# ScalarE expands the second inverse of a chunked delta rule, and convolution steps and transposes take other places in the loop

### What is the reference?

```python
qkv = jax.nn.silu(causal_dwconv(qkv, conv_w))          # 4 taps
a_mat = jnp.where(strict, bc[..., :, None] * jnp.einsum('bhncd,bhnsd->bhncs', kc, kc) * decay, 0.0)
sol = lax.linalg.triangular_solve(a_mat + jnp.eye(CHUNK), rhs, left_side=True, lower=True, unit_diagonal=True)
# then one step of the state for each chunk
v_new = u_i - w_i @ S
o_i = q_i @ S + qk_i @ v_new
S = S * gl_i + k_i @ v_new
```

### What does the change do?

GpSimd's `expand` is gone. ScalarE writes `T_` with eight activations, each a block column of 32 for the four heads, scaled by a mask column that now holds -1 in place of 1. The subtraction from the identity is done on the 32-wide rows before the inversion (one small VectorE operation a tile), and the one after it falls away on both engines. ScalarE, TensorE and SyncE take the transposes of the new tokens, `prepare` and the store in another order; `fill` gives 17 pieces ahead of the inverse levels and 6 among them, where it gave 15 and 8. VectorE runs `transposed_bases` ahead of the first convolution steps and the other steps between later stages; `from_state` is split in two. `meanwhile` runs `convolve`, or in the last group four steps of the 31-tap convolution.

```diff
 # SyncE: store_y(it.g - 1) moves behind the eight loads of base_blocks
 # TensorE
@@ inverses
-            inv.after(eng, g, 3)
+            inv.after(eng, g, 2)
...
-            fill(2)
+            fill(1)
             for j in range(2):
                 x_copied.after(eng, g, 5 + j)
                 settle()
                 last_d(j)
-            fill(2)
+            fill(1)
@@ body
             if it.chain:
+                transposes(it)
                 silu_done.after(eng, it.g)
                 prepare(it, 0)
-                transposes(it)
+                prepare(it, 1)
                 if it.y_before:
                     y_transpose(it, it.g - 1, 1)
-                prepare(it, 1)
                 key_value_transposes(it, 0)
                 fill(2)
                 state_products(it, 0)
-                fill(15 if it.fill else 14)
+                fill(17 if it.fill else 16)
 # ScalarE
+        def expand(it):
+            rows_in.after(eng, it.g)
+            vhat_full.after(eng, it.g * 2 - 1)
+            for j in range(2):
+                for b in range(N_BASE):
+                    at = C_BLK * P + b * BASE
+                    eng.activation(T_[j][:, :, b * BASE:(b + 1) * BASE], rows_N[:, j, :].rearrange("p (h c) -> p h c", c=BASE),
+                                   ACT.Identity, scale=consts[:, at:at + 1]).then_inc(expanded.sem, 1)
@@ body
+                take_h(it)
                 prepare(it, 0)
-                take_h(it)
+                prepare(it, 1)
                 if it.y_before:
                     take_y(it, 1)
-                prepare(it, 1)
...
+                norm(it.g + 2)
+                expand(it)
                 for j in range(2):
                     take_mid_x(it, j)
                 take(it, "c4")
                 for j in range(2):
                     take_last_x(it, j)
-                norm(it.g + 2)
 # VectorE
@@ prepare
+            r = rows_A[:, j, :].rearrange("p (h c) -> p h c", c=BASE)
+            reduced.after(eng, T, 1)
+            eng.tensor_tensor(r, r, mid(id_base[:, :], H), ALU.subtract).then_inc(reduced.sem, 1)
@@ transposed_bases
-            r = rows_NT[:, :, :].rearrange("p j (h c) -> p (j h) c", c=BASE)
-            eng.tensor_tensor(r, mid(id_base[:, :], 2 * H), r, ALU.subtract).then_inc(inv.sem, 1)
@@ body
                 from_state(it, 0)
-                convolve(it, 0, 0)
-                convolve(it, 0, 1)
-                convolve(it, 1, 0)
+                state_decay(it, 0)
                 if not it.fill:
-                    conv_ops(12)
+                    conv_ops(9)
                 transposed_bases(it)
-                convolve(it, 1, 1)
...
+                meanwhile(it, (0, 0), (0, 1), (1, 0))
                 for j in range(2):
                     mid_level(it, j)
-                convolve(it, 2, 0)
-                convolve(it, 2, 1)
+                meanwhile(it, (1, 1), (2, 0), (2, 1))
                 for j in range(2):
                     last_level(it, j)
-                convolve(it, 3, 0)
-                convolve(it, 3, 1)
+                normed(it.g + 2, (0,))
+                meanwhile(it, (3, 0), (3, 1))
                 decayed(it, 0)
...
                 output_sumsq(it, 0)
-                normed(it.g + 2, (0,))
-                output_rows(it, 0)
-                from_state(it, 1)
-                decayed(it, 1)
-                convolve(it, 4, 1)
-                convolve(it, 5, 0)
-                convolve(it, 5, 1)
+                meanwhile(it, (4, 1), (5, 0), (5, 1))
+                decayed(it, 1)
+                normed(it.g + 2, (1,))
+                output_rows(it, 0)
+                state_decay(it, 1)
+                from_state(it, 1)
                 new_state(it, 1)
                 output_sum(it, 1)
-                normed(it.g + 2, (1,))
 # GpSimd: expand(it) is gone, prepare stays
```

More of the change, by code:

```diff
@@ L224, in deltanet_pass @@
     o_rs = Signal(sem("p1_o_rstd"))
-    vec_in, difs, facs, a_mat, qk_d, reduced = parts(sem("p1_vec_differences_factors_a_qk_base"), 2, 3, 4, 2, 1, 1)
+    vec_in, difs, facs, a_mat, qk_d, reduced = parts(sem("p1_vec_differences_factors_a_qk_base"), 2, 3, 4, 2, 1, 2)
     vb_in = Signal(sem("p1_v_scaled"))
-    inv = Signal(sem("p1_inverse"), 13)
+    inv = Signal(sem("p1_inverse"), 12)
     base_in = Signal(sem("p1_base_blocks_in"), 2 * H * 16)
@@ L233, in deltanet_pass @@
     masked = Signal(sem("p1_base_masked"))
-    whole = Signal(sem("p1_base_whole"))
-    expanded = Signal(sem("p1_base_expanded"), 2)
+    expanded = Signal(sem("p1_base_expanded"), 2 * N_BASE)
     rhs = Signal(sem("p1_rhs"), 2)
@@ L250, in deltanet_pass @@
         scalar=[bank_taken, x_sq, x_ln, x_rs, gate_e, silu_done, z_exp, squares, r_ln, ktok_in, x_copied,
-                vh_in, o_sq, o_ln, o_rs],
+                vh_in, o_sq, o_ln, o_rs, expanded],
         vector=[x_nrm, conv, hist, gate_a, gate_g, z_silu, vec_in, vb_in, inv, rhs, o_q, vd_in, st_dec,
                 state, o_sum, o_red, y_rows, sol_steps],
-        gpsimd=[du_mask, masked, whole, expanded])
+        gpsimd=[du_mask, masked])
     env["p1_done"] = y_out
@@ L364, in body @@
             load_x(it.g + 2)
-            if it.y_before:
-                it.taken(eng, "y1")
-                store_y(it.g - 1)
             if it.chain:
@@ L374, in body @@
                                       rows_A[:, j, h * BASE:(h + 1) * BASE]).then_inc(base_in.sem, 16)
+                if it.y_before:
+                    it.taken(eng, "y1")
+                    store_y(it.g - 1)
                 for n, blocks in enumerate((sol, solT)):
@@ L592, in inverses @@
             for j in range(2):
-                inv.after(eng, g, 4 * j + 7)
+                inv.after(eng, g, 4 * j + 6)
                 settle()
                 last_x(j)
-            fill(2)
+            fill(1)
             for j in range(2):
@@ L600, in inverses @@
                 last_d(j)
-            fill(2)
+            fill(1)
         def solved(it, j):
             T = it.g * 2 + j
-            inv.after(eng, it.g, 12 + j)
+            inv.after(eng, it.g, 11 + j)
             rhs.after(eng, T)
@@ L1000, in from_state, with state_decay @@
             T = it.g * 2 + j
-            egc, egl = evecs[j][:, 0:4], evecs[j][:, 4:8]
+            egc = evecs[j][:, 0:4]
             ks_full.after(eng, T)
             eng.tensor_tensor(o[:, :, :], B4, bcast(egc, P), ALU.mult).then_inc(o_q.sem, 1)
+        def state_decay(it, j):
+            T = it.g * 2 + j
+            ks_full.after(eng, T)
             state.after(eng, T - 1)
-            eng.tensor_tensor(S[:, :, :], S[:, :, :], bcast(egl, P), ALU.mult).then_inc(st_dec.sem, 1)
+            eng.tensor_tensor(S[:, :, :], S[:, :, :], bcast(evecs[j][:, 4:8], P), ALU.mult).then_inc(st_dec.sem, 1)
         def transposed_bases(it):
             rowsT_in.after(eng, it.g)
-            r = rows_NT[:, :, :].rearrange("p j (h c) -> p (j h) c", c=BASE)
-            eng.tensor_tensor(r, mid(id_base[:, :], 2 * H), r, ALU.subtract).then_inc(inv.sem, 1)
             vhat_full.after(eng, it.g * 2 - 1)
-            inv.after(eng, it.g, 1)
             for j in range(2):
@@ L1021, in mid_level @@
                     expanded.after(eng, it.g)
-                    inv.after(eng, it.g, 3)
+                    inv.after(eng, it.g, 2)
                 eng.tensor_scalar(M[j][up, :, dn], d_mid[j][up, :, :], -1.0, None, ALU.mult).then_inc(inv.sem, 1)
@@ L1096, in conv_ops, with meanwhile @@
                 conv_done[0] = n + 1
+        def meanwhile(it, *units):
+            for b, half in units:
+                if it.fill:
+                    convolve(it, b, half)
+                else:
+                    conv_ops(4)
         def body(it):
@@ L1112, in body @@
                 from_state(it, 0)
-                convolve(it, 0, 0)
-                convolve(it, 0, 1)
-                convolve(it, 1, 0)
+                state_decay(it, 0)
                 if not it.fill:
-                    conv_ops(12)
+                    conv_ops(9)
                 transposed_bases(it)
-                convolve(it, 1, 1)
                 if not it.fill:
                     glu_part(it, 1)
+                meanwhile(it, (0, 0), (0, 1), (1, 0))
                 for j in range(2):
                     mid_level(it, j)
-                convolve(it, 2, 0)
-                convolve(it, 2, 1)
-                if not it.fill:
-                    conv_ops(6)
+                meanwhile(it, (1, 1), (2, 0), (2, 1))
                 for j in range(2):
                     last_level(it, j)
-                convolve(it, 3, 0)
-                convolve(it, 3, 1)
-                if not it.fill:
-                    conv_ops(6)
+                normed(it.g + 2, (0,))
+                meanwhile(it, (3, 0), (3, 1))
                 decayed(it, 0)
-                convolve(it, 4, 0)
-                if not it.fill:
-                    conv_ops(4)
+                meanwhile(it, (4, 0))
```

(3 more changed lines are left out.)

### Where does the old version spend its time?

One profiled execution on the slowest core, in us unless ns is written; L12 is line 12 of the kernel. 1 busy time (PEld: TensorE's weight loads), 2 busy tenths in 40 slices (PEclk: granted clock), 3 DMA queues, 4 the chain that ended last, 5 costly groups with the idle time before them and its releaser, 6 DMA issues.

```text
span 2501.4 us, 41863 instructions
## 1 busy us (share of the span) xinstructions
PE 2224.0 (89%) x13920; PEld 1552.4 (62%) x13921; DVE 1482.6 (59%) x3775; ACT 695.3 (28%) x1701; POOL 386.4 (15%) x383
## 2 busy tenths in 40 slices
PE   7978888887888748999999775999999999999997
PEld 6867777776777647666666343555555555555554
DVE  2677676776767787998999915333333333333332
ACT  2322313133241323221232120322222222222322
POOL 0001000000100000000000001333333333333332
PEclk9988898988989878999999877999999999999998
DMA  5001000010100322221111226694667773799543
GB/s 185 20 9 37 27 10 29 9 37 1 37 28 9 95 84 71 76 77 65 45 59 48 75 90 262 239 383 161 262 263 302 304 279 116 309 411 378 212 181 123
DMA packets 120280, 338.14 MB, mean 135 GB/s; under 512 B 41640, under 2 KB 56104, under 8 KB 103792
## 3 DMA queue, kind: packets, MB, share of 16 engines
q1 hardware_dynamic: 94896, 278.05, 29.3%
q0 software_dynamic: 25280, 58.79, 6.9%
HBM read 293.75 MB, written 66.06 MB: 144 GB/s over the span
## 4 chain that ended last, share of the span: by engine, by line
PE 69%; DVE 20%; issue 5%; DMA 3%; ACT 2%; SPq 1%; POOL 0%; DVEq 0%; POOLq 0%; ACTq 0%
PE bank L2037 22%; PE bank L2049 11%; PE bank L1367 7%; PE bank L1402 7%; PE bank L431 6%; DVE conv_out L1558 4%; DVE base_blocks L979 3%; DVE base_update L976 3%; DVE qkv L900 2%; PE bank L2024 2%; PE bank L486 2%; PE bank L2045 2%; DMA expert_w<-in_w_up 1%; PE bank L444 1%; PE bank L1432 1%
## 5 line engine op out<-in xcount | busy, mean ns | idle before, releaser
L2037 PE MATMUL bank<-expert_w,gathered_T 128*64 128x256 f32 x4992 | 573.4, 382 | 11.7 <-issue 5.6
L2037 PEld LDWEIGHTS bank<-expert_w,gathered_T 128*64 128x64 f32 x4992 | 353.9, 137 | 230.0 <-issue 61.1
L431 PE MATMUL bank<-hT,mixer_weights 128*128 128x256 f32 x1536 | 355.7, 392 | 0.0
L431 PEld LDWEIGHTS bank<-hT,mixer_weights 128*128 128x128 f32 x1536 | 299.0, 197 | 43.1
L2049 PE MATMUL bank<-expert_w,hidden_T 128*64 128x512 f32 x1248 | 298.2, 598 | 0.0
L2162 DVE COPY gate_rows<-bank 128x128 f32<-128x128 f32 x156 | 45.5, 292 | 312.3 <-ACT sigmoid_gate L2099 312.3
L1367 PE MATMUL bank<-hT,mixer_weights 128*128 128x256 f32 x896 | 197.4, 382 | 0.8 <-ACT hT L1455 0.7
L1558 DVE SCALAR_TENSOR_TENSOR conv_out<-glu,dw_taps,conv_out 128x256 f32<-128x256 f32 x480 | 192.6, 477 | 0.0
L1367 PEld LDWEIGHTS bank<-hT,mixer_weights 128*128 128x128 f32 x896 | 171.3, 191 | 25.2 <-ACT hT L1455 1.6
L1558 DVE SCALAR_TENSOR_TENSOR conv_out<-qkv,dw_taps,conv_out 128x256 f32<-128x256 f32 x420 | 168.9, 478 | 0.0
L2243 POOL DMA_INDIRECT out<-normed_sums,entries_store x78 | 79.6, 1021 | 548.9 <-DVE normed_sums L2157 539.4
(11 more groups left out here) (308 smaller groups left out, 3202.1 us busy)
## 6 DMA issues: line engine op xcount, KB each, us to landing
expert_w<-in_w_gate SPq DMA_DIRECT2D x64, 1024.0 KB
expert_w<-in_w_up SPq DMA_DIRECT2D x64, 1024.0 KB
expert_w<-in_w_down SPq DMA_DIRECT2D x64, 1024.0 KB, 14.7
x_group<-in_x SPq DMA_DIRECT2D x16, 1024.0 KB, 5.5
residual<-in_x SPq DMA_DIRECT2D x8, 1024.0 KB, 9.3
x_rows<-x_mixed SPq DMA_DIRECT2D x8, 1024.0 KB, 5.1
h_rows<-h_ffn SPq DMA_DIRECT2D x8, 1024.0 KB, 7.4
mixer_weights<-in_w_in SPq DMA_DIRECT2D x3, 2048.0 KB, 18.4
```

The source lines that it names most:

```text
L431: ins = eng.matmul(dst[:, (q // 2) * G_TOK:(q // 2 + 1) * G_TOK], w_sb[:, k, c * P:(c + 1) * P], hT[:, k, :], start=(k == 0), stop=(k == K ...
L2037: ins = eng.matmul(bGU[part][q * TOK:(q + 1) * TOK, 0:2 * COLS], xT[:, c, j * TOK:(j + 1) * TOK], wgu[half][:, :, k, at:at + COLS], start= ...
```

### How fast was the old version?

| what | value |
|---|---|
| median of 3 runs | 2508.86 us (2507.51 to 2509.16) |
| the profiled execution | 2503.5 us, its span 2501.4 us |
| PE busy over the span | 2224.0 us (89%) |
| DVE busy | 1482.6 us (59%) |
| ACT busy | 695.3 us (28%) |
| POOL busy | 386.4 us (15%) |
| one group, 680 to 787 us: PE, DVE, ACT, POOL busy | 90.98, 76.51, 32.16, 8.73 us of 107.00 |
| granted TensorE clock in that group | 0.90 |

### Did it help?

Run time went down by 3.6%.

The changed kernel takes 2416.82 us (median of 4 runs, 2416.57 to 2418.02), the kernel before 2508.19 us (median of 4, 2501.79 to 2509.16): a ratio of 0.9642, 95% interval 0.9625 to 0.9659. That is 91 us less, more than the range allowed. The two profiled executions took 2503.5 and 2418.0 us, 85.5 us apart; the one of before lies some 5 us under its median. One execution of the kernel before, run beside the last two experiments, took 3337.05 us at a granted clock of 0.642 against 0.93 in the others and is left out everywhere.

A forecast was written before the change was run, and what follows sets the result against it. TensorE was taken to work nearly without a break but for two idle stretches of almost 8 us a group. Saving 8 to 9 us in seven groups and 0 to 3 in the last, about 58 us, gave 2450 us, range 2433 to 2476.

The forecast's parts named there:

- the gain of one group: Each of the seven groups with a following one: wait, slower matmuls and preparation together save 8 to 9 us.
- The wait of 7.75 us: TensorE's idle time ahead of the first inverse level, waiting for inverseT: filled or gone in each group.
- The three convolution half steps: VectorE steps ahead of the inverseT spread, about 5 us; without them and a subtraction the spread ends about 6 us sooner.
- The slower matmuls behind the wait: Sixteen TensorE matmuls behind the idle time took 4.94 us against 3.72 us; 1 us or more comes back.
- Preparation and transposes: Group end at SiLU: preparation starts about 2 us later with 3 us of transposes already behind it; near zero in sum.
- the last group: 0 to 3 us: Last group: no such gain in projection and more convolution steps ahead of its levels, so only 0 to 3 us saved.

The follow-up runs named there:

- the last two experiments: Changed kernel with GpSimd's spread, convolution order and pieces 15 and 8 put back together: 2498.48 us; changed kernel with the last group's old order: 2422.04 us.

### Why was the prediction wrong?

The forecast was 2450 us with a range of 2433 to 2476 us; 2416.8 us was measured against 2508.2 us. The direction and the mechanism in the seven groups with a following one were right, and the size was too small: 59 us forecast, 91 us measured. For the last group the mechanism was wrong too.

**The main cause.** In the kernel before, TensorE stood 7.5 to 8.8 us ahead of the first inverse level in each of the first seven groups, waiting for VectorE to spread the transposed inverse. (The trace has 81.3 us of this wait, but 25.2 us of it is the last group, where VectorE is the limit.) Three parts of the change remove the wait and shorten the path behind it: the spread stands ahead of the convolution steps, GpSimd no longer runs beside those steps, and two pieces of projection moved from behind the level to ahead of it. With these three undone together the wait is back (7.3 to 9.0 us) and the kernel took 2498.5 us, 82 us of the 91 us. The rest of the change is worth some 10 us, 9 of them in the last group and 0.2 us in each other one. With the GpSimd part alone undone the kernel took 2424.2 us, with the convolution order alone 2443.2 us, with the pieces alone 2447.6 us. They add 64 us singly and 82 us together (67 and 78 us by the ratios to the kernel before). Most of the excess is GpSimd: undone alone, it slows steps that nobody waits for; with the convolution steps ahead of the spread it slows steps on the path, and the spread begins 11.4 us after the inversion's end where it begins 9.4 us with the convolution order alone undone.

**The step that failed: the gain of one group was summed to 8 to 9 us; it was 10.96 us.** A group is measured on TensorE, from its first matmul over `qk_squares`, which opens the preparation, to that of the next group: 107.1 us before, 96.2 us after, means of seven. Term by term, in such means:

- The wait of 7.75 us "filled or gone": the wait itself was 8.0 us in the mean and is nearly nothing after (0.38 us at most). The stretch from the first projection matmul of a group (L419 before, L418 after) to the first level shrank by 4.5 us though two pieces moved into it, and the stretch behind the level lost 3.5 us with those pieces. Together 8.0 us: right. One reading under it was not. The three convolution half steps were put at about 5 us, and with the subtraction they took 7.2 us (776.68 to 783.90 in the group read); the spread then came 6.0 us sooner in that group, as forecast, only because it now waits 1.2 us for its data.
- The slower matmuls behind the wait, "1 us or more", 1.2 us by the rows: measured 2.4 us. Of this, 0.4 us are the matmuls of the level itself (1.06 us before, 0.69 us after). The rest is in the sixteen projection matmuls behind them. The 4.94 us of the forecast were read from one group, and that group was the mildest of the seven. The chain of waits of the kernel before has the same sixteen matmuls for each group (start us, us, what):

```profile
139.59 5.76 PE bank L431 x16
...
247.53 6.39 PE bank L431 x16
...
355.90 5.13 PE bank L431 x16
...
463.79 5.79 PE bank L431 x16
...
571.60 6.49 PE bank L431 x16
...
679.80 5.31 PE bank L431 x16
...
786.51 4.87 PE bank L431 x16
```

Their mean is 5.7 us against 3.65 us for later ones in the same chain, so 2.0 us a group.

- Preparation and transposes, "near zero in sum": the forecast's own figures, 2 us later but with 3 us of transposes behind it, leave 1 us, and no reason was given for putting that at nothing. Measured, the preparation starts 1.9 us later behind the solve, and from its first matmul to the first projection matmul it is 2.5 us shorter (18.5 to 16.0 us): 0.6 us gained, and 1.0 us in the group read. That transposes in front are held up by the copy of y was forecast and is what the trace shows (a wait of 4.50 us in the group read). What was not seen is that this costs more than it gives: with the transposes behind the first preparation again the kernel took 2409.3 us, 7.5 us less, so this part of the change loses 1.5 us a group. SiLU, which comes 3.0 us sooner behind the solve in the group read, hides that.
- The terms as measured, 8.0 + 2.4 + 0.6, give the 11.0 us; as forecast, 7.75 + 1.2 + 0, they give 9.0 us, which the forecast cut to "8 to 9" and, for a total of 58 us, to little over 8. The kernel has seven such groups, so the miss of 2.7 to 2.9 us a group is some 20 us.

**The second step that failed: "the last group: 0 to 3 us". It was 10.9 us** (118.0 to 107.1 us, from the same mark to the first VectorE operation of the next pass). That group has no projection to hide and is limited by VectorE, and there every microsecond of VectorE counts, idle or slowed. The forecast weighed the steps that now stand ahead of the levels as a delay. They are work that VectorE has to do before the pass can end, and they moved into its idle time. In the kernel before it stood 4.9 us ahead of the first level's results; with the last group's old order put back alone it stood 5.3 us there again and the group took 3.8 us more. With GpSimd's spread put back alone the group took 1.8 us more: the eight convolution steps ahead of the spread took 5.93 us beside it and 4.13 us without it. With the transposes put back alone it took 1.9 us more, but there the mark at which the group begins also comes sooner, so this need not be a saving. The rest of the 10.9 us was not taken apart.

**What was left out: GpSimd beside VectorE.** The forecast gave no term to the end of GpSimd's spread. The kernel before has six convolution steps at 4.94 us, which take 2.46 us where GpSimd is idle. The traces show the slowing on two kinds of operation. With GpSimd's spread put back alone a pair of TENSOR_SCALAR took 2.64 us beside it and 0.61 us without it. With the three parts undone together six SCALAR_TENSOR_TENSOR took 4.52 us against 2.46 us. The Trainium skill, page "SBUF — State Buffer", section "SBUF: two separate sides", says that VectorE and GpSimd share one pair of SBUF ports as an exclusive lock, held for a whole instruction, and that VectorE's operations with two SBUF inputs or in a two-port mode are those that need it. The SCALAR_TENSOR_TENSOR, which read two SBUF tensors, agree; in which mode the TENSOR_SCALAR ran no trace shows. Undone alone this part is worth 7 us by the medians; its trace places 1.8 us in the last group and nothing clear of scatter in the others. With the steps ahead of the spread it lengthens the wait itself, by the 2.0 us a group said above.

The rest of the miss, some 5 us, is in the base: the profiled execution of before was 5 us below the median of its kernel, which no part of the forecast touched.

### What carries over to other kernels?

A wait that an engine shows in each round is a difference of two arrivals: count what shortens either one, and what the idle time does to the work behind it, over all rounds and not in one. Where several edits act on one wait, the gain of each depends on the others, so undo them together as well as singly. In the round where another engine is the limit, do a new sum: there the question is only how much of that engine's time is idle or slowed, and work moved into its idle time is a gain even if it stands ahead of something. Putting work in front of a wait fills it only if the buffers of that work are free by then: here a quarter of the transposes ran and the rest held up what used to be first.

### What did the runs show of the hardware?

The granted TensorE clock shows the cost of an idle time of 8.79 us. The stretches are the 7.5 us from the first level on in the first group, before, and the 6.06 us behind the first level of the same group, after (stretch: its length, PE, PEld, DVE, ACT, POOL busy with counts, granted clock, DMA share, GB/s). Before:

```profile
138.50:146.00 7.50, 7.47 (x113) 6.12 (x113) 1.55 (x5) 1.07 (x4) 0.00 (x0) 0.65 0.01 2
```

After, where the idle time ahead was 0.38 us:

```profile
131.94:138.00 6.06, 6.06 (x93) 5.14 (x89) 5.05 (x16) 2.85 (x10) 0.00 (x0) 1.00 0.01 3
```

So the stretch after the idle time ran partly at the lower of the two levels, 1.2 GHz, and the other wholly at 2.4 GHz (1.00). The first 3.5 us of the former (138.50 to 142.00) were granted 0.50. The Trainium skill, page "TensorE: Matmul & The Clock Gate", Part 1, has these two levels, the lower one after idleness; the trace agrees.

The price differs from group to group. In the kernel before, idle times of 7.5 to 8.8 us were followed by sixteen matmuls of 4.9 to 6.5 us. With the convolution steps put back ahead of the spread, the three groups with idle times of 3.0 to 3.6 us took 16.1 to 16.2 us from the first level to the solve, and the four with 1.9 to 2.3 us took 14.5 us, as without any idle time.

A VectorE operation that is held up by GpSimd shows in these profiles as a longer operation, not as a wait: with GpSimd's spread put back, the pair of TENSOR_SCALAR beside it has no idle time in front and takes 2.64 us. Such a cost is seen in the duration of the operations only.

ScalarE's eight scaled copies of 128x128 took 2.43 us, less than GpSimd's two operations of 128x512 (2.67 us before), and slowed none of VectorE's convolution steps in the group read: the six beside them took 2.46 us, as elsewhere.
